# GpSimd splits the first half of the output weight after 16 instead of 24 of the second modulation's 32 partial sums

## The edit

The constant 24 that divided GpSimd's list becomes 16 there; everywhere else it stays 24 (the buffers, the loads, the waits of ScalarE and VectorE). So GpSimd does sums 1 to 16, the eight splits, then sums 17 to 32.

```diff
-    MOD_FIRST = 3 * KT
+    MOD_FIRST, MOD_EARLY = 3 * KT, 2 * KT
...
-        for q in range(MOD_FIRST):
+        for q in range(MOD_EARLY):
             mod_piece(q)
 
         for j, k in enumerate(WO0_ORDER):
...
-        for q in range(MOD_FIRST, N_MOD):
+        for q in range(MOD_EARLY, N_MOD):
             mod_piece(q)
```

## What the kernel has to compute

```python
mod = (silu(c) @ w_ada + b_ada)[:, None, :]
sh1, sc1, gt1, sh2, sc2, gt2 = jnp.split(mod, 6, axis=-1)
h = rmsnorm(x, g_mix) * (1.0 + sc1) + sh1
proj = h @ w_in
y_mla = mla_mixer(...)            # chunk-causal, 4 heads, blocks of 128 queries
y_pool = pool_mixer(...)
mix = jnp.concatenate([y_mla, y_pool], axis=-1) @ w_o
x = x + gt1 * mix
h = rmsnorm(x, g_ffn) * (1.0 + sc2) + sh2
x = x + gt2 * ((silu(h @ w_gate) * (h @ w_up)) @ w_down)
return rmsnorm(x, g_final)
```

## Baseline

| | before |
|---|---|
| time, median of 3 | 1009.78 us |
| the profiled execution: its time, its span | 1010.19 us, 1008.4 us |
| TensorE (PE) busy | 976.7 us, 97% |
| GpSimd (POOL) busy | 428.4 us, 42% |
| ScalarE (ACT), VectorE (DVE) busy | 447.0 us, 647.6 us |
| share of TensorE in the chain that ended last | 86% |

### One profiled run, no edit

How to read it: one execution, slowest core, us unless ns; L and a number is a source line. 1 busy time by engine, 2 the same in 40 slices (tenths; PEclk the granted TensorE clock), 3 DMA queues, 4 the chain that set the end, 5 groups by cost and what they waited for, 6 DMA issues and landing times.

```text
span 1008.4 us, 12428 instructions
## 1 busy us (share of the span) xinstructions
PE 976.7 (97%) x4557; PEld 801.8 (80%) x4557; DVE 647.6 (64%) x770; ACT 447.0 (44%) x749; POOL 428.4 (42%) x343
## 2 busy tenths in 40 slices
PE   4999999998999999999999999999999999999997
PEld 0688877797888887888888888888888888888885
DVE  5638977685634469984663764764766764747853
ACT  1582256885622675534243243243244442634442
POOL 1333785699512240164454455455452200037503
PEclk9899999999999999999999999999999999999999
DMA  8903200641225253645635635635547998665632
GB/s 316 378 24 100 80 1 1 199 132 46 85 84 167 84 167 82 187 148 159 199 122 157 194 130 157 186 138 156 180 144 284 319 358 330 241 202 171 213 126 104
DMA packets 119960, 165.19 MB, mean 164 GB/s; under 512 B 8726, under 2 KB 61786, under 8 KB 119900
## 3 DMA queue, kind: packets, MB, share of 16 engines
q1 hardware_dynamic: 119900, 164.40, 48.7%
HBM read 124.26 MB, written 40.11 MB: 163 GB/s over the span
## 4 chain that ended last, share of the span: by engine, by line
PE 86%; POOL 5%; DMA 2%; DVE 2%; ACT 2%; SPq 1%; issue 1%; POOLq 0%; DVEq 0%; ACTq 0%
PE PS L2354 41%; PE PS L2388 21%; PE PS L2272 9%; PE PS L2003 8%; PE PS L2066 3%; POOL MODACC L853 3%; DMA ADAS<-in_w_ada 2%; POOL MODRING L852 1%; PE PS L2192 1%; ACT HTf L1002 1%; DMA MODRING<-in_w_ada 1%; PE PS L2206 1%; PE PS L2302 1%; SPq L474 0%; PE PS L2039 0%
## 5 line engine op out<-in xcount | busy, mean ns | idle before, releaser
L2388 PE MATMUL PS<-RE 128*128 128x512 f32 x924 | 210.2, 389 | 0.0
L2388 PEld LDWEIGHTS PS<-RE 128*128 128x128 f32 x924 | 173.5, 188 | 36.4 <-issue 0.5
L1452 DVE TENSOR_TENSOR RE<-REraw,RE 128x1024 fp32r<-128x1024 f32 x77 | 108.2, 1442 | 71.5 <-ACT RE L1291 70.8
L1291 ACT ACTIVATE RE<-REraw 128x1024 fp32r<-128x1024 f32 x77 | 81.4, 1061 | 100.7 <-DMA REraw<-t_scratch 66.4
L2354 PE MATMUL PS<-HT,WS 128*128 128x512 f32 x528 | 123.3, 389 | 0.1
L2354 PE MATMUL PS<-HB,WS 128*128 128x512 f32 x528 | 123.2, 389 | 0.0
L2354 PEld LDWEIGHTS PS<-HT,WS 128*128 128x128 f32 x528 | 99.0, 188 | 21.0 <-issue 0.5
L2354 PEld LDWEIGHTS PS<-HB,WS 128*128 128x128 f32 x528 | 99.1, 188 | 20.6
L2354 PE MATMUL PS<-HT,W 128*128 128x512 f32 x480 | 110.8, 389 | 0.0
L2354 PEld LDWEIGHTS PS<-HT,W 128*128 128x128 f32 x480 | 89.9, 188 | 18.6
L1853 DVE TENSOR_TENSOR SG<-PS,PV 128x512 f32<-128x512 f32 x22 | 15.1, 685 | 95.8 <-PE PS L2354 95.6
(11 more groups left out here) (274 smaller groups left out, 1836.8 us busy)
## 6 DMA issues: line engine op xcount, KB each, us to landing
REraw<-h_scratch SPq DMA_DIRECT2D x77, 256.0 KB, 4.9
h_scratch<-SG SPq DMA_DIRECT2D x55, 256.0 KB, 2.4
TW<-in_w_down SPq DMA_DIRECT2D x22, 512.0 KB, 4.6
t_scratch<-TW SPq DMA_DIRECT2D x44, 256.0 KB, 5.0
REraw<-t_scratch SPq DMA_DIRECT2D x44, 256.0 KB, 4.9
ADA<-in_w_ada SPq DMA_DIRECT2D x10, 1024.0 KB, 9.3
REraw<-in_w_down SPq DMA_DIRECT2D x33, 256.0 KB, 6.2
X<-in_x SPq DMA_DIRECT2D x16, 512.0 KB, 8.9
```

What stands on the lines that cost most here:

```text
L1291: act.activation(RE[e][:, HI], REraw[e][:, LO], ACT.Copy).then_inc(S["d_hi"], 1)
L1452: dve.tensor_tensor(out_, full, hi.bitcast(F32), ALU.subtract).then_inc(ready, 1)
L2388: ins = pe.matmul(PS[:, D_BASE[p] + j, :], RE[e][:, a, 0, tok(j)], RE[e][:, b, 1, :], start=p in (1, 2, 7) and i == 0 and x_ == 0, stop=i ...
```

## Forecast, written ahead of the run

TensorE was taken to set the time. Its turn of the third chunk 2.6 us later, with slow products of about 1.5 us, meant about 4.2 us lost in sum, giving 1014.0 us, between 1012.0 and 1016.0.

## Timing with the edit

The edit hardly moved the run time (+0.29%).

| | before | after |
|---|---|---|
| time, median of 7 runs each on one chip | 1011.52 us (1009.44 to 1011.98) | 1014.02 us (1012.83 to 1014.82) |
| ratio after : before | | 1.0029, 95% interval 1.0017 to 1.0041 |
| the profiled execution: its time, its span | | 1014.57 us, 1012.8 us |
| TensorE, GpSimd busy | | 979.1 us (97%), 428.1 us (42%) |
| share of TensorE, GpSimd, ScalarE, VectorE in the chain that ended last | | 88%, 3%, 3%, 3% |

The kernel became slower by 0.29%, some 2.9 us (the ratio goes by the means of the runs; the medians differ by 2.5). GpSimd's share of the chain fell from 5% to 3%, and ScalarE's and VectorE's rose from 2% to 3% each.

What follows compares the result with a forecast made beforehand.

Steps and rivals of the forecast that it cites:

- the pause before the first piece of the projection goes: TensorE's idle 3.01 us before the projection vanishes, since the first split then waits only for scores near 219 us.
- TensorE comes to the turn of the third chunk about 4.5 us earlier: With the pause and slower products gone, TensorE reaches this turn near 250 us instead of 254.63.
- the first four splits are paced by the scores of their heads: On GpSimd, four splits follow their heads' scores, the last ending at 225.97; five splits from there make 235.8.
- the 24 sums are done near 252.9: On GpSimd, eight sums of 17.15 us in all follow the splits and end at 252.9; before, at 234.
- ScalarE stands until then: At the end of block 4, reached well before 250, ScalarE waits for the 24 sums until 252.9.
- VectorE's queue stands behind it: Two low halves, a latent, a turned block and the second chunk's column sum wait behind ScalarE, at least 0.68 us each.
- the turn is released by the column sum of the second chunk near 257.2: TensorE's turn of the third chunk starts 2.6 us later than before, after an idle stretch of some 7 us.
- the slow products behind the old pause come again behind the new one: On TensorE, the slow products of the old pause now follow the new one, about 1.5 us.
- the next scores also wait for an exponential: On TensorE after the turn, scores wait for an exponential from the delayed queue; no separate size given.
- nothing behind takes the loss back: Behind this place TensorE is busy nearly all the time, so the loss of about 4.2 us stays.
- the start of the turn: TensorE's turn of the third chunk was forecast to start near 257.2, not 254.63: 2.6 us later.
- The strongest way to the other side: ScalarE's and VectorE's backlog stalls under 3 us, most of 4.5 us gained stays, some 1008 us; faster by over 0.2%: 0.05.

## Afterwards

### Why the prediction was right, and which of its terms were off

The main cause of the outcome: with eight sums of the second modulation moved behind the splits of the output weight, the third chunk of sums is done about 18 us later, and ScalarE waits for it before it goes on with attention. That wait (8.39 us) stops VectorE (10.41 us), and TensorE stands for 5.91 us at its turn of the third chunk (the transposes of its sums), where it stood for 3.01 us before at the first piece of the projection. 5.91 less 3.01 makes 2.90. Behind each pause TensorE's products run slow for a while, which costs nearly the same both times (1.57 us behind the old pause, 1.61 behind the new), so the stretch of TensorE's work around them grew by 2.94 us. The timed change is 2.9 us (ratio 1.0029, 1.0017 to 1.0041, that is 1.7 to 4.1 us); that it meets the trace so closely is partly luck.

When ScalarE was freed of the wait, by other load buffers for those sums, the stall fell to 2.84 us and the time to that of the kernel before (ratio 1.0001, 0.9992 to 1.0010). That shows the path through ScalarE's and VectorE's queues. In the changed kernel the sums are done 1.97 us after TensorE is ready for the turn, and the other 3.94 of the 5.91 us pass in the queues. Freeing ScalarE gave back 3.07 of these and not 3.94, because the sums then took 0.82 us longer, in two steps that ran beside VectorE's low halves (1.80 and 1.02 us in place of 1.30 and 0.70). With ScalarE freed and the turn two heads later as well no stall was left, and the kernel was 0.54% faster than before.

Point by point:

- That the pause before the first piece of the projection goes, and TensorE comes to the turn of the third chunk about 4.5 us earlier: right. The turn's place was reached at 251.73, which is 250.25 on the scale of the trace before (less the 1.48 us by which the two differ ahead of the change), against 254.63. That is 4.38 us earlier.
- That the first four splits are paced by the scores of their heads and the 24 sums are done near 252.9: right but for the lengths. The fourth split began 0.1 us behind its scores, and the sums ended at 253.70, that is 252.22. The last five splits took 10.28 us (227.55 to 237.83) and not 9.8. The eight sums took 15.87 us and not the 17.15 of the trace before: their first step took 0.70 us in place of 1.53, and VectorE stood still beside most of them.
- That ScalarE stands until then, that VectorE's queue stands behind it, and that the turn is released by the column sum of the second chunk near 257.2: right in kind, forecast a microsecond too late. The turn began at 257.64, that is 256.16, 1.5 us later than before and not 2.6, and the idle stretch was 5.91 us and not some 7. From the last sum to the end of the column sum it was 3.79 us (253.70 to 257.49), of which VectorE's five steps took 3.09; at 0.68 each they would take 3.4.
- That the slow products behind the old pause come again behind the new one, 1.5 us: right. The loss grew from 1.53 us at the turn (256.16 less 254.63) to 2.94 at the first scores of the next block, 1.41 more. The granted clock was 0.50 (the lower of the two levels, 1.2 GHz) from 254 to 258 us and 0.68 from 258 to 262. The old pause of 3.01 us had brought it down as well (0.50 from 236.2 to 239 us before), and so did the one of 2.84 us in the changed kernel with ScalarE freed (0.57 from 253 to 257).
- That the next scores also wait for an exponential: not so here. TensorE shows no such wait: it was at the slow transposes until after the exponential had ended (it ended by 258.85, the scores began at 259.23). It did show, as 0.78 us, in the changed kernel with only the turn put two heads later.
- That nothing behind takes the loss back: right. It is 2.94 us at 268.90 and 2.9 at the end (spans of 1012.8 and 1008.4, less 1.48).

So the mechanism held and the size was 2.9 us in place of 4.2: the term that was too large is the start of the turn, by 1.0 us, 0.7 of it from sums that ended earlier and 0.4 from a shorter way through ScalarE's and VectorE's queues. That the median of 1014.02 fell on the forecast of 1014.0 is luck: the forecast added its 4.2 to 1009.78 us, and the seven runs of the kernel before had a median of 1011.52.

The strongest way to the other side that the prediction named was a stall of under 3 us with the gain kept, near 1008 us. With ScalarE freed and the stall at 2.84 us the kernel was at the time of before (1010.06 against 1009.84 us), not faster: such a stall costs its own length and the slow products once more, which is about what the old pause had cost.

The row that names GpSimd as releaser of the 5.91 us is a lesson of its own. The turn waits for two things, the sums and VectorE's column sum of the chunk before; the named one was done 3.9 us earlier. Putting only the turn two heads later, away from the sums, left a stall of 5.34 us at the next transposes of probabilities, and the kernel was 4.6 us slower than before (ratio 1.0046, 1.0032 to 1.0059).

### What to carry to other kernels

When a block of work moves later on an engine off the critical path, list everyone who waits for its count, and follow each waiter's own queue to the bottleneck engine: here the direct reader of the sums was 2 us short of its data, and a third engine, which only needed their load buffers free, made it 6. A pause of the bottleneck engine that is removed is worth its length and the slow stretch behind it, but only if no other pause takes its place within the same stretch; look for the latest time at which each later waiter still loses nothing, and move waiter and buffers with the work. Where a row names a releaser that had long been done, look in the code for the other wait of the same instruction.

### What the runs showed of the hardware

In these traces instructions of VectorE and GpSimd took longer side by side where both read SBUF. Two low halves on VectorE whose inputs both lie in SBUF took 1.29 us in the changed kernel, and GpSimd's step that began 0.19 us after their start took 1.58 us in place of 0.70; in the changed kernel with ScalarE freed of its wait the same two took 2.38 us, beside steps of the sums on GpSimd of 1.80 and 1.02 us in place of 1.30 and 0.70. The low half with one input in PSUM, next in line, took 0.68 us in both, with a GpSimd step beside it.

```profile
254.59 1.58 POOL L852 TENSOR_SCALAR MODRING<-MODRING,CS 128x512 f32<-128x512 f32 x1
256.26 1.26 POOL L853 TENSOR_TENSOR MODACC<-MODACC,MODRING 128x512 f32<-128x512 f32 x1
```

These rows are GpSimd's in the changed kernel, just behind the last of the 24 sums. The Trainium skill says in its page "SBUF — State Buffer", section "Who interferes with whom", that a VectorE instruction with two SBUF inputs contends with a GpSimd instruction that reads SBUF, and one with at most one such input (outside the performance modes that use two ports) does not. The durations above agree.

The slow stretch behind a pause was not of one length. Behind the 5.91 us four transposes took 1.06 us at 258.52 and 0.60 at 261.63; in the changed kernel with only the turn put later, behind 5.34 us and a second wait of 0.78, they still took 1.05 us at 260.13, and the granted clock came back to full only after 261. What set the difference was not tried.
